# q and k rows of a band attention: transposed by TensorE, or by DMA transposes of 16-bit planes

## The edit

TensorE's transposes of the q and k rows in the last layer are gone, and so are the copies of ScalarE and VectorE that brought them from PSUM to bqT and bkT. Instead ScalarE splits each scaled tok into two planes of 16-bit words (lower and upper half of each float); SP writes them to HBM ahead of the load of the first half of a tile, waits until they are written ahead of the load of the fourth half, and behind that load issues one DMA transpose of 512 rows by 512 columns of 16-bit words, which puts the two halves of each float side by side again in bqT or bkT. The tile is the v tile for q, and the z tile for k. The two norm weights are multiplied once, and ScalarE puts the product on bkT ahead of the scores. A wait of TensorE on the copies ahead of one product's tile is gone with them, and one semaphore is merged with another.

```diff
...
@@ -146,7 +147,7 @@
 
             def put(self, name, shape, dt=F32):
                 t = nc.alloc_sbuf_tensor_at(name, shape, dt, offset=self.at)
-                self.at += nbytes(shape)
+                self.at += nbytes(shape) // (2 if dt == U16 else 1)
                 assert self.at <= self.end, (name, self.at, self.end)
                 return t
 
@@ -317,12 +318,14 @@
                      (ins[n][0] for n in ("w_in", "w_branch", "w_out", "w_up", "w_down", "a_w_in_2", "a_w_out_2",
                                           "b_w_in_2", "b_w_out_2"))))
         bsq = r.put("bsquares", [P, TB, 512])
+        planes = r.put("row_planes", [P, TB, 2, 512], U16)
 
 
         SKEW, BAND = 7 * P, 2 * P + C
         na_skew = nc.dram_tensor("na_bias_copies", (NAH, GRID, SKEW), F32, kind="Internal").ap()
         root_rows = nc.dram_tensor("root_rows", (P, TB), F32, kind="Internal").ap()
         gc_rows = nc.dram_tensor("gc_rows", (TB, H, P), F32, kind="Internal").ap()
+        row_planes = nc.dram_tensor("row_planes_kept", (2, T, 2, 512), U16, kind="Internal").ap()
         band_skew = nc.dram_tensor("band_bias_copies", (H, C, BAND), F32, kind="Internal").ap()
 
         block = ctx.enter_context(nc.Block())
@@ -332,10 +335,12 @@
         def _(sp):
             count = [0]
 
-            def tile(name, loads, col, k0=0, turn=0, halves=0, width=512, between=None):
+            def tile(name, loads, col, k0=0, turn=0, halves=0, width=512, between=None, before=None, ready=None, behind=None):
 
                 k = k0
-                for n in [size for load in loads for size in ((load + 1) // 2, load // 2)]:
+                for j, n in enumerate([size for load in loads for size in ((load + 1) // 2, load // 2)]):
+                    if before and j in before:
+                        before[j]()
                     if between and k == 2:
                         sp.wait_ge(S("x_landed0"), 16)
                     if between and k > 2:
@@ -354,7 +359,11 @@
                                          src[:, :, j, :]).then_inc(S(f"w_landed{slot}"), 16)
                     else:
                         src = src.rearrange("(k p) n -> p k n", p=P)[:, :, bass.ds(col, width)]
+                        if ready and j in ready:
+                            ready[j]()
                         sp.dma_start(raw[:, slot, 0:n, 0:width], src).then_inc(S(f"w_landed{slot}"), 16)
+                    if behind and j in behind:
+                        behind[j]()
                     count[0] += 1
                     k += n
 
@@ -423,12 +432,36 @@
                 tile("up", FOUR, UP1 * 256, width=256)
                 loop(UP2 - 1, 8, lambda i, kw: tile("up", FOUR, i * 256 + (UP1 * 256 + P), **kw))
                 loop(4, 2 * len(DOWN2), lambda i, kw: tile("down", DOWN2, i * 512, 2 * UP1, **kw))
+            def turned_rows(gi, part):
+
+                n = gi * 2 + part
+
+                def write():
+                    sp.wait_ge(S("b_planes"), n + 1)
+                    sp.dma_start(row_planes[part].rearrange("(t p) w c -> p t (w c)", p=P),
+                                 planes[:, :, :, :].rearrange("p t w c -> p t (w c)")).then_inc(S("b_written"), 16)
+
+                def written():
+                    sp.wait_ge(S("b_written"), n * 16 + 16)
+
+                def turn_back():
+                    sp.dma_start_transpose((bqT, bkT)[part][:, :, :].bitcast(U16),
+                                           row_planes[part].rearrange("t w c -> (t w) c")).then_inc(S("b_turned"), 16)
+                return dict(before={0: write}, ready={3: written}, behind={3: turn_back})
+
             for name, part in (("a", 3), ("b", 4)):
                 if parts >= part:
 
+                    first = turned_rows(0, 0)
                     for j in range(3):
                         for k in range(4):
+                            if name == "b" and (j, k) == (2, 0):
+                                first["before"][0]()
+                            if name == "b" and (j, k) == (2, 2):
+                                first["ready"][3]()
                             tile(name + "_in", [4], j * D, 4 * k)
+                            if name == "b" and (j, k) == (2, 2):
+                                first["behind"][3]()
                             if name == "b" and j:
                                 if (j, k) == (1, 0):
                                     sp.wait_ge(S("band_cut"), 1)
@@ -439,11 +472,12 @@
                                 sp.dma_start(bbias[a * C:(a + 1) * C, h:h + HG, 0:w], src).then_inc(S("band_landed"), 16)
 
                     def group(i, kw):
-                        tile(name + "_in", FOUR, i * 512 + 3 * D, **kw)
+                        tile(name + "_in", FOUR, i * 512 + 3 * D, **kw, **(turned_rows(i, 1) if name == "b" else {}))
                         for j in range(3):
-                            tile(name + "_in", FOUR, i * 512 + (j * D + 512), **kw)
+                            tile(name + "_in", FOUR, i * 512 + (j * D + 512), **kw,
+                                 **(turned_rows(i + 1, 0) if name == "b" and j == 2 else {}))
                     loop(3, 32, group)
-                    tile(name + "_in", FOUR, 3 * 512 + 3 * D)
+                    tile(name + "_in", FOUR, 3 * 512 + 3 * D, **(turned_rows(3, 1) if name == "b" else {}))
                     for k0, loads in ((0, [4, 4, 4]), (12, [4])):
                         for col in (0, 512, 1024):
                             tile(name + "_out", loads, col, k0)
@@ -521,10 +555,7 @@
             t, w = h["tile"], h["width"]
             if h["start"] and t == IN_AUX[0]:
                 pe.wait_ge(S("d_v_rows"), 8)
-            elif h["start"] and t == IN_AUX[1]:
-                pe.wait_ge(S("b_out0"), 8)
-                pe.wait_ge(S("b_out1"), 8)
-            elif h["start"] and t >= 2:
+            elif h["start"] and t >= 2 and t not in IN_AUX:
                 for tb in range(TB):
                     pe.wait_ge(S(f"read_out{tb}"), pl.tiles(t - 1))
             pe.wait_ge(S("lo_done"), pl.halves(m + 1))
@@ -919,7 +950,7 @@
                 feed_forward(T_UP1, 0, UP1, DOWN1, 0)
                 act.dma_start(alog[:, :], ins["a_a_log_2"][0].partition_broadcast(P)).then_inc(S("ab_landed"), 16)
                 act.dma_start(dtb[:, :], ins["a_dt_bias_2"][0].partition_broadcast(P)).then_inc(S("ab_landed"), 16)
-                act.dma_start(wab[:, :, :], W["a_in"][:, 4 * D:].rearrange("(k p) n -> p k n", p=P)).then_inc(S("wab_landed"), 16)
+                act.dma_start(wab[:, :, :], W["a_in"][:, 4 * D:].rearrange("(k p) n -> p k n", p=P)).then_inc(S("ab_landed"), 16)
                 feed_forward(T_UP2, UP1, UP2, DOWN2, 1)
 
             def sums_of_squares(src, dst, junk, event=None, after=None, blocks=range(TB)):
@@ -1102,7 +1133,7 @@
                 A(abT[:, :], AX[3][:, 0:T], ACT.Copy).then_inc(S("ab_out"), 1)
                 yield
                 yield
-                act.wait_ge(S("ab_landed"), 32)
+                act.wait_ge(S("ab_landed"), 16 * 3)
                 A(alog[:, :], alog[:, :], ACT.Exp)
                 act.wait_ge(S("ab_sum"), 1)
                 A(beta[:, :, :], gx[:, :, :], ACT.Abs)
@@ -1151,16 +1182,22 @@
                 A(bss[:, :, :], bss[:, :, :], ACT.Sqrt).then_inc(S("b_root"), 1)
                 yield
                 yield
-                yield
-                act.wait_ge(S("b_turned"), n + 1)
-                for e in range(2):
-                    i = A((bqT, bkT)[part][:, e, :], AX[0][:, e * T:(e + 1) * T], ACT.Copy,
-                          scale=head_gains[:, 1 + part:2 + part])
-                i.then_inc(S("b_out0"), 1)
-                yield
+                act.wait_ge(S("b_normed"), n + 1)
+                if not isinstance(gi, int) or gi or part:
+                    act.wait_ge(S("b_written"), n * 16)
+                words = tok[:, :, :].bitcast(U16).rearrange("p t (c w) -> p t w c", w=2)
+                for w in range(2):
+                    e = A(planes[:, :, w, :], words[:, :, w, :], ACT.Copy)
+                e.then_inc(S("b_planes"), 1)
+                for _ in range(4):
+                    yield
 
             def band(gi):
-                for _ in range(8):
+                for _ in range(5):
+                    yield
+                act.wait_ge(S("b_turned"), gi * 32 + 32)
+                A(bkT[:, :, :], bkT[:, :, :], ACT.Copy, scale=head_gains[:, 3:4]).then_inc(S("b_gained"), 1)
+                for _ in range(3):
                     yield
                 for pr in range(2):
                     n = gi * 2 + pr
@@ -1291,6 +1328,7 @@
                 dve.wait_ge(S("gains_landed"), 16 * 4)
                 V.tensor_tensor(gains[:, 2, :], gains[:, 2, :], gains[:, 4, :], ALU.mult)
                 dve.wait_ge(S("consts_landed"), 16 * 10)
+                V.tensor_tensor(head_gains[:, 3:4], head_gains[:, 1:2], head_gains[:, 2:3], ALU.mult)
                 dve.wait_ge(S("ln_sd"), 1)
```

(34 more changed lines are left out.)

## The computation

```python
def rms_norm_2(x, w):
    return x * lax.rsqrt(jnp.mean(x * x, axis=-1, keepdims=True) + EPS) * w

def chunk_band_attention(h, w_in, q_norm_w, k_norm_w, rel_bias, w_out):
    proj = h @ w_in                                  # 256 x 8192
    q = rms_norm_2(proj[..., :B_INNER].reshape(bsz, t, 16, 128), q_norm_w)
    k = rms_norm_2(proj[..., B_INNER:2 * B_INNER].reshape(bsz, t, 16, 128), k_norm_w)
    v, z = proj[..., 2 * B_INNER:3 * B_INNER], proj[..., 3 * B_INNER:]
    s = einsum('bchd,bmhd->bhcm', q_n, k_n) * scale + bias     # for each chunk of 64 rows
    p = softmax(where(valid, s, -inf))
    o = einsum('bhcm,bmhd->bchd', p, v_n)
    return (o * silu(z)) @ w_out
```

## Baseline

| | before |
|---|---|
| time, median of 3 | 2354.2 us (2353.66 to 2354.31) |
| time of the profiled execution | 2353.48 us |
| its span | 2351.7 us |
| PE busy | 2341.4 us, 100% of the span |
| PEld busy | 1964.7 us, 84% |
| DVE busy | 1516.2 us, 64% |
| ACT busy | 1223.3 us, 52% |
| chain that ended last | PE 95%, DVE 2%, ACT 1%, DMA 0% |
| DMA queue of SP (q1) | 422.69 MB, 57.4% of 16 engines |
| granted TensorE clock | 1.00 |

### One profiled run, no edit

The page is one execution under the profiler, slowest core; times in us unless marked ns, Lnnn a source line. Parts: engine busy times, 40 slices in busy tenths (PEclk is TensorE's granted clock), DMA queues, the critical chain, the costliest instruction groups (busy, mean ns, idle before and its releaser), DMA issues.

```text
span 2351.7 us, 35087 instructions
## 1 busy us (share of the span) xinstructions
PE 2341.4 (100%) x12183; PEld 1964.7 (84%) x12183; DVE 1516.2 (64%) x2146; ACT 1223.3 (52%) x1931; POOL 66.7 (3%) x92
## 2 busy tenths in 40 slices
PE   9999999999999999999999999999999999999999
PEld 7887788888888888888888878888887888888887
DVE  5657655556577775477776668787876755555554
ACT  5445544444466554355554475756565455555543
POOL 0011200000200000000000000000000000000000
PEclk9999999999999999999999999999999999999999
DMA  8665555565656655666655655555554575646555
GB/s 273 219 207 178 170 192 189 180 199 186 222 179 196 194 182 197 186 195 191 193 183 192 189 157 167 153 169 152 162 151 147 182 223 163 194 153 187 169 169 171
DMA packets 289498, 432.66 MB, mean 184 GB/s; under 512 B 32977, under 2 KB 129137, under 8 KB 289265
## 3 DMA queue, kind: packets, MB, share of 16 engines
q1 hardware_dynamic: 282976, 422.69, 57.4%
q10 hardware_dynamic: 6416, 8.56, 1.1%
HBM read 429.07 MB, written 7.10 MB: 185 GB/s over the span
## 4 chain that ended last, share of the span: by engine, by line
PE 95%; DVE 2%; ACT 1%; DVEq 1%; issue 0%; DMA 0%; ACTq 0%
PE gemm L559 22%; PE gemm L561 22%; PE gemm L560 22%; PE gemm L547 7%; PE aux L547 7%; PE gemm L539 4%; PE aux L539 3%; PE aux L1939 2%; DVE w_lo L504 1%; PE aux L561 1%; PE aux L560 1%; PE aux L559 1%; ACT w_hi L494 1%; PE aux L2180 0%; PE aux L2399 0%; PE aux L2380 0%
## 5 line engine op out<-in xcount | busy, mean ns | idle before, releaser
L504 DVE TENSOR_TENSOR w_lo<-raw,w_hi 128x1024 fp32r<-128x1024 f32 (+1 forms) x800 | 959.0, 1208 | 571.0 <-ACT w_hi L494 566.2
L494 ACT ACTIVATE w_hi<-raw 128x1024 fp32r<-128x1024 f32 (+1 forms) x800 | 815.5, 1042 | 505.8 <-PE gemm L561 408.1
L559 PE MATMUL gemm<-w_lo,hT 128*128 128x512 f32 x1600 | 637.7, 399 | 0.7 <-DVE hT L1224 0.5
L561 PE MATMUL gemm<-w_hi,hT 128*128 128x512 f32 x1600 | 624.9, 391 | 0.0
L560 PE MATMUL gemm<-w_hi,hT 128*128 128x512 f32 x1600 | 624.1, 390 | 0.0
L559 PEld LDWEIGHTS gemm<-w_lo,hT 128*128 128x128 f32 x1600 | 300.9, 188 | 64.6 <-issue 4.1
L561 PEld LDWEIGHTS gemm<-w_hi,hT 128*128 128x128 f32 x1600 | 300.5, 188 | 63.5
L560 PEld LDWEIGHTS gemm<-w_hi,hT 128*128 128x128 f32 x1600 | 301.1, 188 | 58.6 <-issue 0.2
L547 PE MATMUL gemm<-hT,w_hi 128*128 128x512 f32 x704 | 216.7, 392 | 0.0
L547 PE MATMUL aux<-hT,w_hi 128*128 128x512 f32 x672 | 207.6, 390 | 0.0
L559 PE MATMUL gemm<-w_lo,yT_hi 128*128 128x512 f32 x472 | 184.5, 391 | 0.5 <-DVE yT_lo L1467 0.5
(11 more groups left out here) (337 smaller groups left out, 2218.7 us busy)
## 6 DMA issues: line engine op xcount, KB each, us to landing
raw<-in_w_up SPq DMA_DIRECT2D x336, 256.0 KB, 2.9
raw<-in_w_in SPq DMA_DIRECT2D x144, 512.0 KB, 4.3
raw<-in_a_w_in SPq DMA_DIRECT2D x128, 512.0 KB, 3.7
raw<-in_b_w_in SPq DMA_DIRECT2D x128, 512.0 KB, 4.2
raw<-in_w_down SPq DMA_DIRECT2D x76, 512.0 KB, 4.6
raw<-in_w_branch SPq DMA_DIRECT2D x32, 512.0 KB, 4.8
raw<-in_w_out SPq DMA_DIRECT2D x32, 512.0 KB, 4.7
raw<-in_a_w_out SPq DMA_DIRECT2D x32, 512.0 KB, 3.8
```

The lines of the kernel that those rows point to most:

```text
L494: nc.scalar.activation(hi, src, ACT.Copy).then_inc(S("hi_done"), 1)
L504: nc.vector.tensor_tensor(lo, src, hi.bitcast(F32), ALU.subtract).then_inc(S("lo_done"), 1)
L559: nc.tensor.matmul(dst, xh, wl[:, k, :], start=h["start"] and k == 0, stop=False)
L561: mm = nc.tensor.matmul(dst, xl, wh[:, k, :], start=False, stop=h["stop"] and k == h["n"] - 1)
```

## Measured

New time over old: 0.9969, so close to no change.

The changed kernel takes 2346.72 us (median of 7, 2346.33 to 2347.27) against 2353.91 us of the kernel before, measured beside it (2353.65 to 2354.31): 7.2 us less, ratio 0.9969 with a 95% interval of 0.9959 to 0.9979. The forecast was 2348 us.

What follows compares the result with a forecast made beforehand. TensorE was taken to bound the kernel where the change acts: 2354.2 - 7.2 us for eight sets of transposes = 2347.0 us, with 1 us allowed for waits 2348 us, range 2345 to 2374 us.

Steps and rivals of the forecast that it cites:

- TensorE's time for 64 transposes: Last layer: eight transposes leave each of eight tiles, 0.90 us a set by the ends of tiles, 7.2 us in all.
- The planes and their write: ScalarE and SP: planes ready near 1909.4, next load 3.4 us late, its w_lo ready near 1917.5, needed about 1918.7.
- The 1 us allowed for waits: Allowance of 1 us in all for waits, taking the forecast to 2348 us.
- the prediction's sum: Kernel time before the allowance for waits: 2354.2 - 7.2 = 2347.0 us.
- The DMA transpose: On SP's queue, with loads queued behind it: reckoned at 3 us; the skill's rate would give 1.5 us, an estimate.
- 2 to 3 us of slack: Time in hand for the load after the DMA transpose, beyond a transpose of 3 us.
- The way to the slower side: One transpose holds SP's queue about 10 us, weights 3 to 4 us late in eight tiles: about 2375 us; slower 0.34.

## Afterwards

### Why the prediction was right

The prediction said that TensorE bounds the kernel where the change acts, that eight transposes less for each of eight sets of rows (the q and the k rows of four groups of heads) are worth 0.90 us a set, 7.2 us in all, that what is added stays hidden but for about 1 us, and so 2348 us.

**The main cause is TensorE's time for 64 transposes, and it came as forecast.** The kernel went from 2353.91 to 2346.72 us, 7.2 us. In the first group the two weight tiles with a set beside them went from 22.6 and 22.7 us to 21.7 and 21.8 us, and the tile without one stayed at 21.76 us. From the first q tile's end to the last z tile's end the layer lost 7.26 us (356.78 to 349.52 us). With only these transposes put back into the changed kernel, unread, the time was 2354.46 us, that of the kernel before. The PSUM copies and TensorE's waits on them, which the change also took away and which stayed out in that run, had no share in it. The busy time of a set, 1.04 us, would have given 8.3 us: the ends of the tiles, 0.90 us apart, were the better price.

**The planes and their write were timed well.** The planes are the two halves of the scaled rows that ScalarE splits off and SP writes to HBM. The prediction had the load behind that write 3.4 us late, and its w_lo (the last preparing step of a half tile of weights, by VectorE) done 1.2 us ahead of TensorE's need. After the change tok was ready at 1908.00 and the planes at 1910.04 (2.0 us, as said), the load went out at 1910.50, 3.9 us later than before if the 0.6 us by which the whole group started later is taken off, its w_hi began at 1915.47 after a wait for the load, and its w_lo was done at 1917.79, 1.6 us ahead of the k tile's end at 1919.37.

**The 1 us allowed for waits was not needed.** With planes, write, transposes and the scaling of bkT all left out, the kernel took 2346.77 us, the same as with them. Without this 1 us the prediction's sum is 2347.0 us, 0.3 us from the measured time. ScalarE did wait 36.7 us for loads, and TensorE none for weights: four raw slots and four split halves stand between a late load and a matmul.

**The DMA transpose was mis-sized, and two errors made up for each other.** It was reckoned at 3 us, with 2 to 3 us of slack for the load behind it, so a queue held for more than 5 to 6 us should have made TensorE wait. It held SP's queue for 4.2 to 6.4 us and landed after a median 7.5 us, and TensorE did not wait even behind the 6.4 us: the slack was larger than reckoned too. That the sum came out without a term for it was in this part luck. How near the edge was, the total does not tell: in group 1's v tile the w_lo of the seventh half, the first load behind the transpose, was done at 1934.57, TensorE wanted it at 1935.7, so 1.1 us remained.

The Trainium skill (Advanced Engine Details and Errata, X-Bar Transpose) expects 350 to 400 GB/s of a DMA transpose, by which the prediction noted 1.5 us beside its 3 us. The Trainium skill (DMA: Bandwidth & Descriptors, Latency and other measured facts) has 261 GB/s for one kernel, with a non-contiguous middle dimension. Here 512 KB in the 2.2 us by which a second transpose right behind the first lengthened the hold would be 238 GB/s, an estimate, nearer to the lower figure. The first transpose, at 4.2 to 6.4 us, held the queue for longer than either rate would give.

**The way to the slower side was real in kind and too dear in size.** The prediction put 2375 us on a queue held for about 10 us, 3 to 4 us in each of eight sets. With the transpose issued twice the queue was held for 5.8 to 8.5 us a set and the kernel took 2349.45 us; issued three times, 8.0 to 11.5 us a set, it took 2364.02 us, 17.3 us more than the changed kernel and not 28 us. The cost was uneven: 8.7 us in group 1 and 2.8 to 3.1 us in each later group. Of idle time TensorE had 5.5 us in group 1's v tile, 1.5 us in each later z tile, and at most 0.4 us in the later v tiles. Group 1's v tile differs in three ways, which no run took apart: its transpose stands behind the sixth load and not behind the fourth, loads of the bias stand in the same queue, and the hold was the longest there, 11.5 us. Beside the idle time there was a price that nobody had in the sum: after a wait of 4.95 us TensorE worked at half its clock for 4.9 us, which lost about 2.4 us.

The range, 2345 to 2374 us, held almost every outcome between the full gain and the slower side, so it says little that the time fell into it. What carries the account is the 7.2 us, which came out by the term that it was forecast for.

### What to carry to other kernels

When TensorE is full, price what leaves it by the ends of equal tiles with and without the piece, not by its busy time. Work moved to a DMA queue is free only as far as the loads behind it have time in hand: read that time as the end of the last preparing step (here w_lo) against the engine's need, in the tightest tile, after the change and not before, since here it fell to 1.1 us while the total showed nothing. And a late load that makes ScalarE wait is no loss by itself; look whether TensorE waits too.

### What the runs showed of the hardware

- In the changed kernel one DMA transpose of 512 rows by 512 columns of 16-bit words kept SP's instruction stream busy for 4.2 to 6.4 us and landed 6.2 to 9.0 us after its issue; with two or three in a row, the last took 1.7 to 2.7 us and landed after 4.3 to 5.0 us. A plain load of the same 512 KB took a median 0.37 us of SP and landed after 4.5 us. SP issued no load while it was held. Why the first is held longer was not tried.
- The transposes move in small packets: packets under 512 bytes were 49744 in the changed kernel, 66384 with every transpose issued twice and 83024 with three, 16640 more for each eight transposes. That is 2080 for one, and for 512 KB about 252 bytes a packet.
- After TensorE had waited 4.95 us for weights, and 0.50 us some 8 us earlier, the granted clock of the stretch 1940 to 1950 us was 0.70: the lower of the two levels, 1.2 GHz, up to 1946 us, and the upper one, 2.4 GHz, behind that. Waits of 1.5 us in later tiles left it at 1.00.
- ScalarE copies 1024 columns of 16-bit words, every second one of the row, in 1.05 us, the same as it takes to round 1024 floats to w_hi.
- A wait costs TensorE more than the idle time that the profile gives: in the run with two transposes the wait of 1.64 us set two matmuls 2.02 us apart that start 0.23 us apart without it, a loss of 1.8 us.
